# Two key and value spans placed among the fill units, and a reordered tail with the merge's sums on GpSimd

## The edit

The list of steps takes two "span" steps behind fills 3 and 9: the first spans of group 2's keys and values. The attention stage then opens with group 1's keys and values (both spans each), and loads and splits group 2's two units again for their second spans. The tail changes the order of splits, turns and residual, lets VectorE make the first pair of y ahead of T_hi, which ScalarE then copies from it, and moves the merge's sums to GpSimd.

```diff
-FIRST_UNIT = FILL_BASE - OUT_UNITS
+SPANS_AHEAD = 2
+FIRST_UNIT = FILL_BASE - OUT_UNITS - SPANS_AHEAD
...
-STEPS += [("fill", n) for n in range(MIXED, FILL_UNITS)]
+SPAN_BEHIND = (3, 9)
+for n in range(MIXED, FILL_UNITS):
+    STEPS += [("fill", n)] + [("span", x) for x, behind in enumerate(SPAN_BEHIND) if behind == n]
...
-DEVIATIONS = {61: (0,), LAST_STEP + 7: (1, 2)}
+DEVIATIONS = {61: (0,), LAST_STEP + 5: (1, 2)}
...
-ROWS = {63: 0, 64: 1, 65: 2, 66: 3, LAST_STEP + 8: 4, LAST_STEP + 9: 5}
-TURNED_AT = {0: (65, 66, 66, 67, 68, 68, 69, 70), 1: (88, 88, 90, 90, 92, 92, 94, 94), 2: KT * (len(STEPS) - 1,)}
+ROWS = {63: 0, 64: 1, 65: 2, 66: 3, LAST_STEP + 7: 4, LAST_STEP + 8: 5}
+TURNED_AT = {0: (65, 66, 66, 67, 68, 68, 69, 70), 1: (87, 87, 87, 87, 91, 91, 95, 95), 2: KT * (len(STEPS) - 1,)}
...
+            def span_step(at, n):
+                pe.wait_ge(out_free, 24 + n + 1)
+                kind, g = SPAN_UNITS[n]
+                project(pe, K, Piece(FIRST_UNIT + at, kind, (0, g), *spans(KEY_SLOTS[g])[0]), ps[SPAN_BANKS[n]]).then_inc(W.used, 1)
...
+SPAN_UNITS, SPAN_BANKS = PAIR_UNITS[:SPANS_AHEAD], (0, 1)
+OPENING_ORDER = {ATT_BASE + n: ATT_BASE + x for n, x in enumerate((2, 3, 0, 1))}
...
-            units = []
+            for n, (kind, g) in enumerate(SPAN_UNITS):
+                add(Piece(FIRST_UNIT + STEP_AT["span", n], kind, (i, g), *spans(KEY_SLOTS[g])[0]))
+            units = [next_unit() for _ in range(2)]
             for n in range(2):
-                for x in range(OPENING_UNITS):
...
+                for unit_at, (kind, g) in zip(units, PAIR_UNITS[2:4]):
+                    add(Piece(unit_at, kind, (i, g), *spans(KEY_SLOTS[g])[n]))
+                    if n:
+                        turn("q", 0 if kind == "k" else 1)
+            for kind, g in SPAN_UNITS:
+                add(Piece(next_unit(), kind, (i, g), *spans(KEY_SLOTS[g])[1]))
+                if kind == "k":
+                    turn("q", 2)
...
-                if what == ("out", FFN_STEPS - 2, 1):
+                if what == ("out", FFN_STEPS - 2, 0):
                     yield "turn", FFN_STEPS - 1
...
+        GATE_SPLITS = {("unit", AT["in", FFN_STEPS - 1, KT // 2 - 1]): 1, ("gate", FFN_STEPS - 1): 1, ("turn", FFN_STEPS - 1): 2}
+        READY_SPLITS = LATE_SPLITS + sum(GATE_SPLITS.values())
...
                 for x in range(4):
+                    if x == 0:
+                        act.wait_ge(y_ready, 4 * n + 1)
+                        act.activation(T_hi[:, pair(0), :], y[:, pair(0), :], ACT.Copy).then_inc(T_high, 1)
+                        continue
                     act.wait_ge(xn_turned, 4 * n + x + 1)
...
-            for u in range(LATE_SPLITS, LATE_SPLITS + 3):
-                split(u)
+            split(READY_SPLITS)
...
         def _(pool):
+            pool.wait_ge(K.hgrn_states, HEADS)
+            for n, scale in enumerate((ALPHA, 2 * ALPHA)):
+                pool.tensor_scalar(eye[:, n, :], ident[:, :], scale, None, ALU.mult).then_inc(eye_ready, 1)
...
+            for h in range(2):
+                pool.wait_ge(weigh, h + 3)
+                pool.tensor_tensor(m[:, half(h)], m[:, half(h)], weighed[:, half(h)], ALU.add).then_inc(merged, 1)
...
-                for u in meanwhile:
-                    split(u)
                 for x in range(4):
-                    dve.wait_ge(T_high, T_parts(n) + x + 1)
+                    if x:
+                        dve.wait_ge(T_high, T_parts(n) + x + 1)
+                    else:
+                        dve.wait_ge(xn_turned, 4 * n + 1)
...
                     ins.then_inc(y_ready, 1)
+                    if ("y", x) in between:
+                        split(between["y", x])
+                    dve.wait_ge(T_high, T_parts(n) + x + 1)
                     dve.wait_ge(y_ready, 4 * n + x + 1)
...
-                dve.wait_ge(weigh, h + 3)
-                dve.tensor_tensor(m[:, half(h)], m[:, half(h)], weighed[:, half(h)], ALU.add).then_inc(merged, 1)
+            split(MERGE_SPLITS)
...
-            norm(0, MIX, [NORM_SPLITS, NORM_SPLITS + 1])
-            for u in range(NORM_SPLITS + 2, FIRST_SPLITS):
+            norm(0, MIX, {("y", 0): NORM_SPLITS, ("low", 1): NORM_SPLITS + 1, ("low", 2): NORM_SPLITS + 2})
+            for u in range(NORM_SPLITS + 3, FIRST_SPLITS):
...
-            for u in range(LATE_SPLITS, LATE_SPLITS + 2):
-                split(u)
-            norm(1, OUT, [LATE_SPLITS + 2])
+            norm(1, OUT, {("low", 1): READY_SPLITS})
...
+            own_rows = lambda k: K.own_h[:, k * OWN:(k + 1) * OWN]
+            pe.wait_ge(K.hgrn_main_free, BANK_0_USE + 1)
+            residual(0, own_rows, MIX, range(4))
             by_unit("hgrn", rows_of, HGRN, range(KT - 2), KT, 0, 1)
...
             turn(MERGED[0], m, 0, 4, turned)
+            residual(0, own_rows, MIX, range(4, KT))
             pe.wait_ge(merged, 2)
             turn(MERGED[1], m, 4, 4, turned)
-            residual(0, lambda k: K.own_h[:, k * OWN:(k + 1) * OWN], MIX)
```

More of the change, by code:

```diff
@@ L68 @@
 RAW_FIRST = 2
+RAW_SHIFT = 3
 class Step:
@@ L106, in raw_place @@
         if u >= ATT_BASE:
-            s = u % RAW_SLOTS
+            s = (u + RAW_SHIFT) % RAW_SLOTS
             loads = RAW_BEFORE + ring_loads((s - RAW_FIRST) % RAW_SLOTS, len(STEPS)) + (u - ATT_BASE) // RAW_SLOTS + 1
@@ L121, in load @@
         if given is None:
-            sp.dma_start(place, self.dram[u, :, :]).then_inc(arrived, 16)
+            sp.dma_start(place, self.dram[OPENING_ORDER.get(u, u), :, :]).then_inc(arrived, 16)
         else:
@@ L340, in step_loads @@
     what, n = STEPS[at]
-    if what == "fill":
+    if what != "out":
         return 1
@@ L725, in load_step @@
                     W.load_step(sp, at, slice(0, DM), W.dram[FILL_BASE + n, :, :])
+                    return
+                if what == "span":
+                    W.load_step(sp, at, slice(0, DM), W.dram[ATT_BASE + n, :, :])
                     return
@@ L1438, in _ @@
                 W.wait(pe, FIRST_UNIT, at)
-                (out_step if what == "out" else fill_step)(at, n)
+                {"out": out_step, "fill": fill_step, "span": span_step}[what](at, n)
                 for part in TURNS_AT.get(at, []):
@@ L1514, in ring_slot @@
 def ring_slot(unit):
-    return (unit - FILL_BASE) % SLOTS
+    return (unit - FIRST_UNIT - OUT_UNITS) % SLOTS
 class Piece:
@@ L1526, in __init__, with number_pieces @@
         self.mark = self.bank_use = self.rope = None
-def number_pieces(pieces):
+def number_pieces(pieces, first=0):
     use = rope = 0
-    for mark, p in enumerate(pieces):
+    for mark, p in enumerate(pieces, first):
         p.mark, p.bank_use = mark, use
@@ L1690, in attention_schedule @@
                         order.append(("values", second))
-                    if step == 6:
+                    if step == (6 if i else 8):
                         turn("v", i, 0)
                         turn("v", i, 1)
-                    if step == 8:
+                    if step == (8 if i else 10):
                         turn("v", i, 2)
@@ L1713, in attention_schedule @@
                     order.append(("values", second))
-    return number_pieces(pieces), order, turns
+    return number_pieces(pieces, -SPANS_AHEAD), order, turns
 def attention_block(nc, K):
@@ L1777, in evacuate @@
                     return
-                act.wait_ge(main_done, p.mark + 1)
+                if p.mark < 0:
+                    W.done(act, p.unit, 0)
+                else:
+                    act.wait_ge(main_done, p.mark + 1)
                 bank = ps[MAIN[p.bank_use % 3]]
@@ L1937, in piece @@
             def piece(p):
+                if p.mark < 0:
+                    return
+                if p.kind == "k" and p.index == (0, 1) and p.first:
+                    for low in K.low_ready:
+                        pe.wait_ge(low, 2 * KT // 2)
                 if p.kind == "k" and p.index == (0, 2) and p.first:
@@ L2221, in hgrn_block @@
         main_done, main_free = sem("main_done"), sem("main_free")
+        K.hgrn_main_free = main_free
         q_sig_made, q_made, f_made, scanned, k_made = sem("q_sig_made"), sem("q_made"), sem("f_made"), sem("scanned"), sem("k_made")
@@ L2225, in hgrn_block @@
         state_done, state_ready, out_done = sem("state_done"), sem("state_ready"), sem("out_done")
+        K.hgrn_states = state_done
         hg_sig, hg_made, squared, rms_done, inv_done = sem("hg_sig"), sem("hg_made"), sem("squared"), sem("rms_done"), sem("inv_done")
@@ L2364, in _ @@
                 act.wait_ge(main_done, DONE[TAIL_BASE + u - SLOTS])
-                tail_split_hi(act, K, u, W.hi[:, u, :])
+                tail_split_hi(act, K, u, W.hi[:, ring_slot(TAIL_BASE + u), :])
         @block.gpsimd
@@ L2493, in _ @@
             for u in range(2):
-                tail_split_lo(dve, K, u, W.hi[:, u, :], W.lo[:, u, :])
+                s = ring_slot(TAIL_BASE + u)
+                tail_split_lo(dve, K, u, W.hi[:, s, :], W.lo[:, s, :])
```

(39 more changed lines are left out.)

## The computation

```python
h = LN_1(alpha * h + 0.5 * swiglu(h, ffn1_w_in, ffn1_w_out))
z = h @ w_mix_in        # q, k, v of 3 groups x 8 heads x 64; q, f, i, g of 8 HGRN2 heads; two gates
o_att  = softmax over the groups' lse of dilated attention, windows (128, 512, 2048), dilations (1, 4, 16)
o_hgrn = rms_norm(chunk_scan(q, 1 - f, v, log f)) * norm_g * silu(g)
m = sigmoid(g_a) * (o_att @ w_pa) + sigmoid(g_b) * (o_hgrn @ w_pb)
h = LN_2(alpha * h + m @ w_o)
h = LN_3(alpha * h + 0.5 * swiglu(h, ffn2_w_in, ffn2_w_out))
h = h + sigmoid(h @ w_pg) * (p @ w_pp)
```

## Where the time went without the edit

| what | before |
|---|---|
| median of 3 runs | 1315.92 us (1315.54 to 1316.72) |
| the profiled execution's own time | 1317.33 us |
| its span on the slowest core (core 7) | 1315.5 us |
| spans of the eight cores | 1311.6 to 1315.5 us |
| TensorE busy | 1297.1 us, 99% |
| VectorE, ScalarE, GpSimd busy | 768.9, 572.6, 385.2 us |
| TensorE busy in 660 to 680, 680 to 700 us | 18.41, 19.43 of 20 us |
| TensorE busy in 1155 to 1176, 1189 to 1204, 1225 to 1290, 1290 to 1304 us | 19.54 of 21, 13.85 of 15, 64.00 of 65, 12.59 of 14 us |
| VectorE busy in the same four | 19.89, 14.07, 55.62, 12.81 us |
| DMA share 1155 to 1290 us | 0.98 to 1.01, at 316 to 338 GB/s |
| merge on VectorE, two products (L2927) and two sums (L2929) | 1173.25 to 1175.99 us; 0.68 and 0.69 us each |
| residual of the mix (L3014) | 16 matmuls, 1.79 us in the chain |

### One profiled run, no edit

How to read it: one execution, slowest core, us unless ns; L and a number is a source line. 1 busy time by engine, 2 the same in 40 slices (tenths; PEclk the granted TensorE clock), 3 DMA queues, 4 the chain that set the end, 5 groups by cost and what they waited for, 6 DMA issues and landing times.

```text
span 1315.5 us, 17534 instructions; the slowest of 8 cores (1311.6 to 1315.5 us)
## 1 busy us (share of the span) xinstructions
PE 1297.1 (99%) x6475; PEld 1077.6 (82%) x6475; DVE 768.9 (58%) x1082; ACT 572.6 (44%) x906; POOL 385.2 (29%) x278
## 2 busy tenths in 40 slices
PE   8999999999999999999999999999999999999997
PEld 7778888888888877888878897988888888877885
DVE  4964555445545588877793433325553442289986
ACT  4533333333333344446784323224432121387885
POOL 0746565565555103040144422232132000010000
PEclk9999999999999999999999999999999999999999
DMA  7243342333344799755663223214511012389993
GB/s 226 57 150 131 129 136 93 123 113 127 97 136 129 209 286 308 217 151 163 203 210 96 77 66 112 81 33 129 156 49 42 23 58 87 131 297 330 336 330 111
DMA packets 78148, 195.27 MB, mean 148 GB/s; under 512 B 9456, under 2 KB 13936, under 8 KB 78064
## 3 DMA queue, kind: packets, MB, share of 16 engines
q1 hardware_dynamic: 76624, 189.44, 45.7%
q10 hardware_dynamic: 1440, 4.72, 1.2%
HBM read 167.65 MB, written 26.48 MB: 148 GB/s over the span
## 4 chain that ended last, share of the span: by engine, by line
PE 83%; DVE 7%; DMA 4%; POOL 2%; ACT 2%; issue 2%; SPq 1%; DVEq 0%; ACTq 0%; POOLq 0%
PE bank L1573 23%; PE bank L165 15%; PE bank L166 15%; PE bank L167 15%; PE bank L2974 2%; PE bank L2978 2%; PE bank L2975 2%; DMA ffn_out_raw<-g_rows 1%; DVE hT_lo L2650 1%; PE bank L2578 1%; PE bank L2565 1%; DMA ffn_lo_raw<-in_xT 1%; DVE w_lo L2650 1%; DMA ffn_out_raw<-s_rows 1%; DVE w_lo L148 1%
## 5 line engine op out<-in xcount | busy, mean ns | idle before, releaser
L148 DVE TENSOR_TENSOR w_lo<-w_raw,w_hi 128x1024 fp32r<-128x1024 f32 (+1 forms) x106 | 123.7, 1173 | 128.8 <-ACT w_hi L1511 107.1
L165 PE MATMUL bank<-w_hi,hT_hi 128*128 128x512 f32 x436 | 172.0, 395 | 1.2 <-DVE hT_lo L1186 1.2
L167 PE MATMUL bank<-w_hi,hT_lo 128*128 128x512 f32 x436 | 170.0, 390 | 0.0
L166 PE MATMUL bank<-w_lo,hT_hi 128*128 128x512 f32 x436 | 169.7, 389 | 0.0
L1573 PE MATMUL bank<-hT_hi,w_hi 128*128 128x512 f32 (+2 forms) x448 | 160.1, 357 | 0.0
L1573 PE MATMUL bank<-hT_lo,w_hi 128*128 128x512 f32 (+2 forms) x448 | 158.2, 353 | 0.0
L1573 PE MATMUL bank<-hT_hi,w_lo 128*128 128x512 f32 (+2 forms) x448 | 157.4, 351 | 0.0
L165 PEld LDWEIGHTS bank<-w_hi,hT_hi 128*128 128x128 f32 x436 | 81.9, 188 | 19.6 <-issue 2.5
L1573 PEld LDWEIGHTS bank<-hT_hi,w_hi 128*128 128x128 f32 x448 | 84.4, 188 | 15.0 <-issue 4.7
L167 PEld LDWEIGHTS bank<-w_hi,hT_lo 128*128 128x128 f32 x436 | 81.8, 188 | 17.3
L166 PEld LDWEIGHTS bank<-w_lo,hT_hi 128*128 128x128 f32 x436 | 82.0, 188 | 16.3
(11 more groups left out here) (415 smaller groups left out, 2970.7 us busy)
## 6 DMA issues: line engine op xcount, KB each, us to landing
w_raw<-in_units SPq DMA_DIRECT2D x138, 512.0 KB, 4.7
acc<-in_units SPq DMA_DIRECT2D x36, 512.0 KB, 18.4
more_raw<-in_units SPq DMA_DIRECT2D x36, 512.0 KB, 18.2
g_rows<-ffn_tiles SPq DMA_DIRECT2D x43, 256.0 KB, 3.5
w_raw<-in_units SPq DMA_DIRECT2D x34, 256.0 KB, 6.6
s_rows<-ffn_s_tile SPq DMA_DIRECT2D x29, 256.0 KB, 2.0
w_raw<-s_rows SPq DMA_DIRECT2D x24, 256.0 KB, 4.1
w_raw<-g_rows SPq DMA_DIRECT2D x22, 256.0 KB, 6.8
```

The lines of the kernel that those rows point to most:

```text
L148: dve.tensor_tensor(self.lo[:, ring_slot(u), 0:width], tile, self.hi[:, ring_slot(u), 0:width].bitcast(F32), ALU.subtract).then_inc(self.r ...
L165: pe.matmul(out, s_hi, m_hi, start=start and x == 0, stop=False, skip_group_check=onto)
L166: pe.matmul(out, s_hi, m_lo, start=False, stop=False, skip_group_check=onto)
L167: last = pe.matmul(out, s_lo, m_hi, start=False, stop=stop and x == n - 1, skip_group_check=onto)
```

## Timing with the edit

The edit hardly moved the run time (+0.34%).

The changed kernel takes 1320.62 us (median of 7 runs, 1319.27 to 1321.41), the kernel before 1315.97 us in the same series. The ratio is 1.0034, with a 95% interval of 1.0024 to 1.0043: slower by 4.65 us. The profiled execution is the quickest of the seven (1319.27 us, span 1317.5 us on core 4), so the traces show a little less than the medians. A few runs (one of the seven of the kernel before, at 1494.51 us) were over 1.5% longer than the rest, in the experiments with a lower granted clock on some cores: the ratios, and the medians of the first four experiments, leave them out.

A forecast was written before the change was run, and what follows sets the result against it. TensorE, busy 99% of the span, was taken to bound both places. The terms 1.6 + 0.7 + 1.0 + 0.9 + 0.8 - 0.2 = 4.8 us, less about a fifth, gave 3.9 us: 1312.0 us, range 1309.9 to 1314.6.

The forecast's parts named there:

- The first spans among the fills: Fill units behind the first mixer: two spans of 24 matmuls let the splits get ahead, a gain of 1.6 us.
- The strongest way to a slower kernel: Group 2's second spans wait some 3 us, GpSimd's sums hold m's turns 2 us more, fill gains vanish: 1317.5 us.
- Two units loaded a second time: Group 2's two units are loaded and split again; set against the fill gain, without a size of its own.
- The tail, units and norms: Tail: moved splits give 1.0 us on late units, new gain and rounding order 0.9 on T_lo, earlier last turn 0.8.
- Residual and merge: Tail: half the residual fills waits for turned HGRN tiles, 0.7 us; GpSimd's sums and a later high part, minus 0.2.
- A fifth reappears as new waits: About a fifth of the 4.8 us sum returns as waits a little later, VectorE being over 90% busy in most of the tail.

The follow-up runs named there:

- the first four experiments: Changed tail alone, 1314.0 us; changed kernel with early spans' copies moved ahead, 1314.85; that plus fifth unit's split behind the copies, 1313.22; changed kernel with 18 extra matmuls, 1318.6.

## Review

### Why the prediction was wrong

The forecast was 1312.0 us, 3.9 us faster; measured were 1320.62 us, 4.65 us slower. The main cause is a step that the forecast did not have. Two products of 24 matmuls each (spans of keys and values) were moved ahead among the fill units, and each leaves its result in a PSUM bank until ScalarE copies it out. ScalarE does so only after the last sixteen passes of the norm, a fill block and a weight split. In the attention stage TensorE goes round three banks, and the early spans held two of them, so its second piece there stood still for 4.0 us, and the 1.2 GHz clock around the end of that idle time cost about 1.7 us more. With the two copies moved ahead of those passes and all else kept, the kernel took 1314.85 us instead of 1320.62.

- *The first spans among the fills give back 1.6 us.* This is the step that failed. The fills themselves gained more: the stretch from the first fill to the norm's last turns, less the 10.9 us of spans moved into it, was 2.8 us shorter. What follows them was 8.6 us longer. On the slowest core's trace, 6.1 us of it were waits: 4.0 us for the bank of the early key span, 1.1 us for another bank, 1.0 us for a split weight. The forecast read what the spans let ScalarE and VectorE catch up with. It did not read who empties the banks that the spans fill, and where that instruction stands in ScalarE's order.
- *The strongest way to a slower kernel: group 2's second spans wait 3 us for normalized tokens, GpSimd's sums hold m by 2 us more.* The size of the first wait was near by luck only: it came from another cause. No trace shows a wait for the tokens, and with the copies moved none appeared. ScalarE had work in 4.8 to 4.9 of 5 us there in both orders.
- *The bank of group 1's first key span* was not in the forecast either. ScalarE's split for the fifth weight unit waits until the first unit is used up, and it stood ahead of the copy out of that bank. With this split moved behind the copies too, the 1.1 us went and the kernel took 1313.22 us, 0.9977 of the time before (0.9966 to 0.9989). From the first fill unit to the turns of hgrn_out that kernel takes 511.8 us against 513.2 before: with both orders put right the early spans gain 1.4 of the 1.6 us forecast.
- *Two units loaded a second time* were set against the gain without a size. Behind the norm's last turns TensorE waits 0.9 to 1.8 us for a split weight, where the kernel before does not wait, and core by core the wait follows the time that ScalarE had waited for that weight's transfer. It stays when the copies are moved (1.1 to 1.8 us). Which loads it stands behind was not tested.
- *The clock* was not thought of. It fell to half on all eight cores at the 4.0 us of idle time. With 18 matmuls without use put into the wait, it stayed at full speed on seven of eight cores, and the stretch from the norm's last turns to the turns of hgrn_out took 467.8 us instead of 469.5. By the Trainium skill (TensorE: Matmul & The Clock Gate, What's actually happening) the gate goes by how busy the engine has been; the trace agrees, with 0.50 granted behind the idle time.
- *The tail, units and norms: 1.0 + 0.9 + 0.8 = 2.7 us.* Right in sum. From the first norm's filler matmuls to the end the changed tail takes 123.2 us instead of 126.0, 2.8 us less. The waits for gT_lo (0.9 us) and for late units (1.2 us) are gone; that for T_lo fell from 1.0 to 0.4 us, 0.6 where 0.9 had been counted.
- *Residual and merge: 0.7 less 0.2, a gain of 0.5 us.* Wrong in sign. From the turns of hgrn_out to the first norm the changed tail takes 30.8 us instead of 30.0. The residual did its part: the waits for the first turned HGRN tiles fell from 0.8 to 0.2 us. With the sums put back on VectorE and all else kept the stretch takes 29.7 us on one core and 29.9 on another (the only two at full clock for nearly all of it), so GpSimd cost about 1 us where 0.2 us had been counted. The first sum took 1.3 us as forecast, but the second took 2.25 us, and VectorE's split beside them 1.94 instead of 1.21 us.
- *A fifth reappears as new waits.* In the tail new waits of 0.9 us for GpSimd's m and 1.2 us for a weight's low part appeared at the merge, and none of note behind it. The tail alone gained 1.8 us by the medians (1314.0 against 1315.76 us, 0.9985, 0.9975 to 0.9995) and 2.0 us by the trace.

The stretches add up to 3.8 us over before, the medians to 4.65. The profiled execution was the quickest of seven, and how long the clock stays low differs from core to core; that this makes up the other 0.9 us was not measured.

### What to carry to other kernels

Work moved forward on one engine keeps its output buffer until another engine's program comes to it. Before such a move, find the instruction that frees the buffer in its engine's order, and all that stands ahead of it; the price of the move is read there, not in the waits that it removes. A hand-over of two short operations to GpSimd in the middle of a chain has to be priced together with what VectorE does at that time.

To settle differences of 1 us, compare stretches between fixed instructions rather than whole times. Where no clock change and no late transfer falls into it, such a stretch repeats within 0.2 us from core to core and from kernel to kernel: 41.4 to 41.5 us for the fill units on all cores of the kernel before and of the one with the changed tail alone, and 30.8 to 30.9 us from the turns of hgrn_out to the first norm on all cores of the five kernels with the sums on GpSimd, while the seven whole times of the changed kernel spread over 2 us.

### What the runs showed of the hardware

- In the changed kernel TensorE idled for 4.0 us (3.6 on one core), after an idle time of 0.9 to 1.8 us that had ended under 4 us earlier. On all eight cores the granted clock fell to 0.50, the 1.2 GHz level, during or just after the idle time. It stayed there for 3.4 us on three cores and 6.8 us on five, although TensorE worked again without a break (on the slowest core 0.50 was granted from 705 to 710 us). Shorter waits did so now and then: a wait of 1.8 us and one of 2.0 us, each in another kernel, lowered the clock for 3.4 us on one core (0.79 and 0.72 in one 5 us stretch), while waits of 1.8 and 1.9 us on other cores of the same two kernels did not.
- GpSimd and VectorE held each other up. GpSimd's first sum ran 1.30 us, from 1177.74 us; VectorE's split, begun at 1178.18 us, took 1.94 us instead of 1.21 (1.22 with the sums on VectorE); GpSimd's second sum, begun at 1179.00 us, took 2.25 us and ended 1.1 us after the split did. Each was longer by nearly the part of the other's instruction that was still to run when it began: the split by 0.73 of 0.86 us, the second sum by 0.95 of 1.12 us. By the Trainium skill (SBUF — State Buffer, SBUF: two separate sides) the two engines share a pair of ports as an exclusive lock: of a VectorE operation with two SBUF inputs and a GpSimd operation that reads SBUF, the one that starts first holds the pair for its whole length, and the other is blocked; the three durations agree within 0.2 us.
